# A two-layer decoder trunk: rotary keys padded with zeros to 128 rows, rotated queries of a head pair side by side

**Profile.** The page is one execution under the profiler, slowest core; times in us unless marked ns, Lnnn a source line. Parts: engine busy times, 40 slices in busy tenths (PEclk is TensorE's granted clock), DMA queues, the critical chain, the costliest instruction groups (busy, mean ns, idle before and its releaser), DMA issues.

```text
span 851.2 us, 11596 instructions
## 1 busy us (share of the span) xinstructions
PE 827.3 (97%) x4041; PEld 689.0 (81%) x4041; DVE 448.5 (53%) x589; ACT 407.5 (48%) x572; POOL 119.7 (14%) x242
## 2 busy tenths in 40 slices
PE   5999999999999999999999999999999999999994
PEld 4878888888888888888888888888877888888883
DVE  3555666655454454555446553545546455665552
ACT  4664444435554444554446544445454544544451
POOL 5400221200000010220000100100121122100221
PEclk9999999999999999999999999999999999999998
DMA  8955564566666656435576665665533435344512
GB/s 261 310 154 166 152 173 128 170 173 175 172 174 179 188 157 186 153 124 167 191 213 177 180 190 146 195 185 170 153 105 89 129 103 181 99 173 169 190 38 99
DMA packets 76649, 139.04 MB, mean 163 GB/s; under 512 B 8840, under 2 KB 13104, under 8 KB 76480
## 3 DMA queue, kind: packets, MB, share of 16 engines
q1 hardware_dynamic: 76320, 137.96, 54.4%
q10 hardware_dynamic: 288, 0.52, 0.2%
HBM read 136.37 MB, written 2.10 MB: 163 GB/s over the span
## 4 chain that ended last, share of the span: by engine, by line
PE 94%; DVE 1%; SPq 1%; DMA 1%; ACT 1%; issue 0%; POOL 0%; ACTq 0%; POOLq 0%
PE ps L1102 27%; PE ps L1104 26%; PE ps L1103 26%; PE ps L1448 2%; PE ps L1447 2%; PE ps L1123 2%; PE ps L1227 1%; DMA raw<-in_w_in_even 1%; PE ps L1416 1%; PE ps L1405 1%; SPq L263 1%; PE ps L1184 1%; PE ps L1422 0%; PE ps L1435 0%; PE ps L1436 0%; PE ps L1434 0%
## 5 line engine op out<-in xcount | busy, mean ns | idle before, releaser
L785 DVE TENSOR_TENSOR w_lo<-raw,w_hi 128x1024 fp32r<-128x1024 f32 (+1 forms) x224 | 281.3, 1256 | 297.9 <-ACT w_hi L511 292.0
L1102 PE MATMUL ps<-w_hi,a_hi 128*128 128x512 f32 (+1 forms) x1024 | 400.6, 391 | 3.7 <-DVE a_lo L810 3.2
L1104 PE MATMUL ps<-w_hi,a_lo 128*128 128x512 f32 (+1 forms) x1024 | 396.1, 387 | 0.0
L1103 PE MATMUL ps<-w_lo,a_hi 128*128 128x512 f32 (+1 forms) x1024 | 395.8, 387 | 0.0
L511 ACT ACTIVATE w_hi<-raw 128x1024 fp32r<-128x1024 f32 (+1 forms) x220 | 232.7, 1058 | 300.9 <-PE ps L1104 300.1
L1102 PEld LDWEIGHTS ps<-w_hi,a_hi 128*128 128x128 f32 x1024 | 192.7, 188 | 43.5 <-issue 3.9
L1104 PEld LDWEIGHTS ps<-w_hi,a_lo 128*128 128x128 f32 x1024 | 192.5, 188 | 38.1
L1103 PEld LDWEIGHTS ps<-w_lo,a_hi 128*128 128x128 f32 x1024 | 192.8, 188 | 35.9
L1019 DVE TENSOR_TENSOR w_lo<-raw,w_hi 128x1024 fp32r<-128x1024 f32 (+1 forms) x32 | 36.2, 1148 | 23.1 <-ACT w_hi L724 22.9
L523 ACT ACTIVATE even<-ps,rstd 128x512 f32<-128x512 f32 (+2 forms) x22 | 14.2, 645 | 38.5 <-PE ps L1104 38.5
L449 POOL TENSOR_TENSOR xs<-xs,work 128x512 f32<-128x512 f32 x7 | 12.9, 1842 | 134.0 <-ACT work L523 134.0
(11 more groups left out here) (186 smaller groups left out, 598.7 us busy)
## 6 DMA issues: line engine op xcount, KB each, us to landing
raw<-in_w_in_even SPq DMA_DIRECT2D x112, 512.0 KB, 3.7
raw<-in_w_in_odd SPq DMA_DIRECT2D x48, 512.0 KB, 3.7
raw<-in_w_out_even SPq DMA_DIRECT2D x32, 512.0 KB, 3.8
raw<-in_w_out_odd SPq DMA_DIRECT2D x32, 512.0 KB, 3.8
raw<-in_w_kv_up SPq DMA_DIRECT2D x16, 512.0 KB, 3.8
raw<-in_w_q_up SPq DMA_DIRECT2D x16, 384.0 KB, 3.4
xs<-in_x SPq DMA_DIRECT2D x6, 256.0 KB, 6.7
even<-in_final_norm SPq DMA_DIRECT2D x1, 1024.0 KB, 6.3
```

The source lines that it names most:

```text
L785: v.tensor_tensor(w_lo[:, s % RING, 0:w], raw[:, s % RAW, 0:w], w_hi[:, s % RING, 0:w].bitcast(F32), ALU.subtract).then_inc(lo_ready, 1)
L1102: m.matmul(acc, a_hi[:, k, tok], hi, start=first, stop=False)
L1103: m.matmul(acc, a_hi[:, k, tok], lo, start=False, stop=False)
L1104: ins = m.matmul(acc, a_lo[:, k, tok], hi, start=False, stop=last)
```

**Old kernel.**

| | before |
|---|---|
| three runs, us | 853.04, 853.26, 857.45 |
| median, us | 853.26 |
| span of the profiled execution, us | 851.2 |
| TensorE matmuls busy | 827.3 us, 97% |
| TensorE weight loads busy | 689.0 us, 81% |
| VectorE / ScalarE / GpSimd busy | 448.5 / 407.5 / 119.7 us |
| TensorE on the chain that ended last | 94% |
| mean granted TensorE clock | 0.995 |

**Computes.**

```python
def mla_attention(q_nope, q_rope, k_nope, k_rope, v):   # 16 heads, SEQ 256, Dn 128, Dr 64, Dv 128
    ...
    def block(args):
        qn_b, qr_b, blk = args
        q_pos = blk * Q_BLOCK + jnp.arange(Q_BLOCK)
        s = (jnp.einsum('bhqd,bhkd->bhqk', qn_b, kn)
             + jnp.einsum('bhqd,bkd->bhqk', qr_b, k_rope)).astype(jnp.float32) * scale
        s = jnp.where(key_pos[None, :] <= q_pos[:, None], s, -jnp.inf)
        p = jax.nn.softmax(s, axis=-1)
        return jnp.einsum('bhqk,bhkd->bhqd', p.astype(vh.dtype), vh)

def odd_layer(x, positions, norm_g, w_in, q_norm_g, w_q_up, kv_norm_g, w_kv_up, w_out):
    ...
    q = (rmsnorm(q_lat, q_norm_g) @ w_q_up).reshape(B, S, MLA_HEADS, MLA_NOPE_DIM + MLA_ROPE_DIM)
    q_nope = q[..., :MLA_NOPE_DIM]
    q_rope = apply_rope(q[..., MLA_NOPE_DIM:], cos[:, :, None, :], sin[:, :, None, :])
    kv = (rmsnorm(kv_lat, kv_norm_g) @ w_kv_up).reshape(B, S, MLA_HEADS, MLA_NOPE_DIM + MLA_V_DIM)
    k_nope = kv[..., :MLA_NOPE_DIM]
    v = kv[..., MLA_NOPE_DIM:]
    k_rope = apply_rope(k_rope, cos, sin)
    o = mla_attention(q_nope, q_rope, k_nope, k_rope, v)
    y = (o * jax.nn.silu(gate)) @ w_out
    return x + y
```

**Change tried.** The rotated key is written twice side by side by GpSimd (`kr_two`), so that one 128-wide transpose puts it on rows 0 to 63 and on rows 64 to 127. ScalarE copies the upper rows to the first half of `kr_z` and the lower ones to the second; the other rows stay at the zero that GpSimd wrote once. GpSimd writes the rotated queries of the two heads side by side in a buffer of their own (`qr_tok`), where one transpose per token block takes both heads (two in place of four). The rotary score product of head h then runs over 128 rows, with the queries of both heads against the key stack that is zero on the other head's rows.

```diff
-        qr_t = even[:, 6912:7424]
+        qr_t = even[:, 6912:7168]
+        qr_tok = even[:, 2048:2304].rearrange("p (t h n) -> p t h n", t=T, h=2)
+        kr_z = even[:, 2304:2816].rearrange("p (h q) -> p h q", h=2)
+        kr_two = even[:, 2816:3072].rearrange("p (t h n) -> p t h n", t=T, h=2)
...
-            def rotate(xv, m1, m2, last):
+            def rotate(xv, m1, m2, outs, last):
...
-                return lambda: g.tensor_tensor(xv, m1, m2, ALU.add).then_inc(last, 1)
+
+                def end():
+                    for out_ in outs:
+                        g.tensor_tensor(out_, m1, m2, ALU.add).then_inc(last, 1)
+                return end
...
+            g.memset(kr_z[:, :, :], 0.0).then_inc(krz_clear, 1)
+            pool.wait_ge(krz_clear, 1)
             pool.wait_ge(kr_evac, 2)
-            end = rotate(kr_tok, *mm[0], kr_roped)
+            end = rotate(kr_tok, *mm[0], [kr_two[:, :, h, :] for h in range(2)], kr_roped)
...
-                ends = [rotate(q_tok[:, :, QH * h + DH:QH * h + QH], *mm[h], q_roped) for h in range(2)]
+                ends = [rotate(q_tok[:, :, QH * h + DH:QH * h + QH], *mm[h], [qr_tok[:, :, h, :]], q_roped) for h in range(2)]
...
             def kr_turned():
                 act.wait_ge(krt_done, 1)
-                a.activation(kr_t, ps[0:ROPE, 6, 0:T * P], ACT.Copy).then_inc(krt_ready, 1)
+                act.wait_ge(krz_clear, 1)
+                for h in range(2):
+                    rows = slice(ROPE * h, ROPE * h + ROPE)
+                    a.activation(kr_z[rows, h, :], ps[rows, 6, 0:T * P], ACT.Copy).then_inc(krt_ready, 1)
...
-                a.activation(qr_t[0:ROPE, :], ps[0:ROPE, 1, :], ACT.Copy).then_inc(qt_ready, 1)
+                a.activation(qr_t, ps[:, 1, 0:T * P], ACT.Copy).then_inc(qt_ready, 1)
...
-                    pe.wait_ge(kr_roped, 1)
+                    pe.wait_ge(kr_roped, 2)
                     for t in range(T):
-                        ins = m.transpose(ps[0:ROPE, 6, P * t:P * t + P], kr_tok[:, t, :], ident[:, :])
+                        ins = m.transpose(ps[:, 6, P * t:P * t + P], kr_two[:, t, :, :].rearrange("p h n -> p (h n)"), ident[:, :])
                     ins.then_inc(krt_done, 1)
...
-                for bank, wide in ((0, DH), (1, ROPE)):
-                    for h in range(2):
-                        for t in range(T):
-                            q0 = QH * h + (0 if bank == 0 else DH)
-                            ins = m.transpose(ps[0:wide, bank, 256 * h + P * t:256 * h + P * t + P], q_tok[:, t, q0:q0 + wide], ident[:, :])
-                    ins.then_inc(qkt_done, 1)
+                for h in range(2):
+                    for t in range(T):
+                        ins = m.transpose(ps[:, 0, 256 * h + P * t:256 * h + P * t + P], q_tok[:, t, QH * h:QH * h + DH], ident[:, :])
+                ins.then_inc(qkt_done, 1)
+                for t in range(T):
+                    ins = m.transpose(ps[:, 1, P * t:P * t + P], qr_tok[:, t, :, :].rearrange("p h n -> p (h n)"), ident[:, :])
+                ins.then_inc(qkt_done, 1)
...
                         m.matmul(o, qn_t[:, 256 * h + P * t:256 * h + P * t + P], kn_t[:, kc], start=True, stop=False)
-                        ins = m.matmul(o, qr_t[0:ROPE, 256 * h + P * t:256 * h + P * t + P], kr_t[:, 0:P * (t + 1)],
-                                       start=False, stop=True)
+                        ins = m.matmul(o, qr_t[:, P * t:P * t + P], kr_z[:, h, 0:P * (t + 1)], start=False, stop=True)
                     ins.then_inc(sc_done, 1)
```

More of the change, by code:

```diff
@@ L221, in build @@
         ang_ready, trig_ready = sem("ang_ready"), sem("trig_ready")
-        kr_landed, krw_ready, kr_done, kr_out, kr_back, kr_evac, kr_roped, krt_done, krt_ready = (
-            sem(n) for n in ("kr_landed", "krw_ready", "kr_done", "kr_out", "kr_back", "kr_evac", "kr_roped", "krt_done", "krt_ready"))
+        kr_landed, krw_ready, kr_done, kr_out, kr_back, kr_evac, kr_roped, krt_done, krt_ready, krz_clear = (
+            sem(n) for n in ("kr_landed", "krw_ready", "kr_done", "kr_out", "kr_back", "kr_evac", "kr_roped", "krt_done", "krt_ready", "krz_clear"))
         rope_seq, q_roped, qkt_done, qt_ready, kt_ready = (sem(n) for n in ("rope_seq", "q_roped", "qkt_done", "qt_ready", "kt_ready"))
@@ L1453, in _ @@
             operands_transposed(0, 0)
-            pe.wait_ge(krt_ready, 1)
+            pe.wait_ge(krt_ready, 2)
             scores(0, 0)
```

**Effect.** Faster: a run takes 1.5% less time than it did.

The changed kernel takes 841.28 us (median of four runs, 840.80 to 841.70), against 855.06 us for the kernel before in the four runs beside it; the ratio is 0.9851 (95% interval 0.9829 to 0.9874). The kernel before spreads more than the changed one: of its 37 runs in this study eleven lie between 856.0 and 857.5 us and the others near 853.0, and the median of four stands between; the fourth and fifth experiment ask why. Profile against profile the spans are 851.2 and 839.8 us, 11.4 us less.

What follows compares the result with a forecast made beforehand. TensorE was taken to set the time in the odd layer's attention pairs: 1.44 plus 0.22 us saved is 1.66 a pair, 13.3 over eight, less 1.6 for waits, about 11.7, giving 841.5 us, range 838.5 to 846.5.

Steps and rivals of the forecast that it cites:

- The price of a change of row count, 0.19 us: Odd layer's attention pairs, TensorE: each change between 64- and 128-row products costs about 0.19 us, next weights not loaded ahead.
- Scores from 4.08 to 2.64 us a pair, 1.44 us less: Score products of a pair, all on 128 rows: 4 x 0.22 + 4 x 0.44 = 2.64 us instead of 4.08.
- Two transposes of 0.11 us less a pair: Query transposes on TensorE, 8 in 0.88 us: two go, 0.22 us less a pair.
- A loss of 1.6 us to the wait for GpSimd's rotation, 0.2 us in every pair: TensorE, 1.4 us earlier against the helper chain's 0.2, waits about 0.2 us a pair for rotated queries; 1.6 us off in all.
- No cost for the clear, the doubled rotation of the key and its second copy: Padded keys' clear, doubled rotation and second ScalarE copy lie in an earlier stage, hidden behind projection blocks: cost nothing.
- The other side, about 854 us: Rival: the 0.19 us belongs to operands or score bank; only transposes save, some 1.8 us. Within 0.5% overall: chance 0.06.
- The range: Whole kernel's forecast time: 838.5 to 846.5 us around 841.5 us.

Runs made afterwards that it cites:

- the fourth: Kernel before, with the first of the eight pairs alone making its four plain score products first and its four 64-row ones after: 851.94 us, ratio 0.9979.
- fifth experiment: Kernel before, nothing edited, traced a second time: 856.69 us, span 855.0 us.

**Why the prediction was right.**

The main cause of the gain is the change between products of 64 and of 128 rows on TensorE, which cost about 0.19 us each, eight times for each of eight head pairs. With the row count of the rotary products put back alone, everything else of the change in place, the kernel took 854.65 us against 853.29 for the kernel before beside it, so the gain was gone; with the old 64-row products of the kernel before merely grouped behind the plain ones, two changes a pair in place of eight, it took 844.17 us, 0.9873 of before.

*The price of a change of row count, 0.19 us.* Right. It was read from a 256-column product that took 0.63 us where 0.44 was due. Grouping took six changes away and 1.17 us of a pair's period with them, 0.195 us each. The loads fit the reason that the prediction gave, that the next weights are not loaded ahead: at a change behind a 256-column product the loads stand idle for 0.33 us and begin only with the product that they serve, and elsewhere they begin 0.11 us before it. The Trainium skill, TensorEngine Tiling (Array Packing), Key Properties, says that a change of tiling mode, not of the tile alone, makes TensorE drain. This case's traces fit that, if a 64-row product counts as another mode, which no run here shows by itself; the 0.195 us is the price that they give. The Trainium skill, TensorEngine Tiling (Array Packing), When to Use Tiling, names row tiling for a contracted length of 64 or less; no run here made two 64-row products at once.

*Scores from 4.08 to 2.64 us a pair, 1.44 us less.* Right in kind and a little small. The starts in the changed kernel are 0.22 and 0.44 us apart, with 64 of the 128 rows of each rotary key filled with zeros, so the filled rows cost nothing that could be seen. But part of the last change's price fell behind the first projection product, where the prediction stopped counting. Up to the second one it is 4.36 us before and 2.80 us now, 1.56 us less, which is eight times 0.195.

*Two transposes of 0.11 us less a pair.* Right. Making them twice again raised the pairs' period from 15.51 to 15.74 us and the kernel from 841.28 to 842.79 us; the period shows it, the times alone would not. In the first pair they bring nothing, since TensorE waits 0.87 us for VectorE ahead of its scores all the same.

*A loss of 1.6 us to the wait for GpSimd's rotation, 0.2 us in every pair.* Right in kind: TensorE now waits there, and it costs 0.13 us in each of five middle pairs. Count in each trace from the start of TensorE's value products. Before, the transposes' loads came after 15.75 us (637.50 to 653.25) and the rotation ended after 14.73 us, a slack of 1.02. In the changed kernel the rotation ends after 14.31 us (636.05 to 650.36). The helpers' chain became 0.42 us shorter, not 0.2: 0.26 of it ahead of the rotation, where VectorE had stood idle for 0.18 us until the second head's scores were there, and 0.16 on GpSimd. TensorE's own way became 1.56 us shorter, not 1.44. That leaves a wait of 0.12 us, and the loads indeed come after 14.37 us and not after 14.19. The periods say the same: without a wait 1.78 us was due a pair (1.56 and 0.22), the way to the second pair's scores, with no wait for the rotation, brought 1.77, the next five brought 1.65 each, and the last pair 1.40, where the loads stood idle 0.42 us for the rotation. Together that is about 1.0 us and not 1.6.

*What the sum left out.* Behind the last pair's scores TensorE has to transpose operands of the next projection, for which VectorE must first make the low part `a_lo`. The last pair's scores brought only 1.07 of their 1.56 us up to these transposes, and then TensorE waited 0.86 us for `a_lo` before the last weights' transposes, and the gain fell from 12.15 to 11.44 us. So 14.0 us were due (eight times 1.56 and seven times 0.22), 1.0 went to the rotation, 1.2 to the waits for `a_lo`, and 0.3 had been missing before the first scores. That leaves 11.5 us, and the spans differ by 11.4. The prediction had 13.3 less 1.6, 11.7 us. Its saving and its losses were both too small by a little, and that the sum came so close is in part luck.

*No cost for the clear, the doubled rotation of the key and its second copy.* No cost is seen. The first pair's scores start 0.32 us later, but 0.29 of that is there from the layer before on (transposes at 372.91 against 373.20), ahead of all the added work, and the same stage with the same added work began at 621.42 us in the kernel with the transposes made twice, earlier than the 621.61 us of the kernel before.

*The other side, about 854 us.* This rival fell with the run that put the row count back. Its number doesn't follow from its own terms either: 853.3 less the 1.8 us of the transposes, with part of that lost to the rotation, lies between 851.5 and 853.3 us, and the late rotated key that should make up the rest was given no price.

*The range.* The time of 841.28 us lies in the middle of it. The difference of the medians, 13.8 us, is more than the profile's 11.4 for a reason that the prediction did not have. In eleven of 37 executions the kernel before loses another 3 to 4 us. In the one of them that was traced, 3.1 us went where TensorE, after a wait of 0.88 us, makes the first pair's scores with their gaps: the granted clock goes to 0.50, that is 1.2 GHz, and by the clock of the stretches it stays there for about 6.8 us. With only the first pair's products grouped, twelve executions lay within 1.2 us of each other at 851.94 us, and none showed it. Taken over all kernels, and told by a mean granted clock of 0.992 or less, it came in 17 of 47 executions where the first pair's products alternate between 64 and 128 rows (11 of 37 of the kernel before, 6 of 10 of the changed kernel with 64-row products put back), and in none of 25 where they don't (4 of the changed kernel, 4 grouped in all pairs, 5 with the transposes made twice, 12 grouped in the first pair alone). So the change, as far as these runs show, takes away the gaps that cost 0.19 us each and with them the loss of clock that they sometimes brought. Why only some executions lose it stays open.

**What to carry to other kernels.**

Keep neighbouring matrix products on one row count: pad a short one with zeros, or group the short ones, since the zero rows cost nothing that could be seen and each change of the count cost 0.19 us here. If padding is awkward, grouping alone had most of it (844.2 of 853.3 us, against 841.3 with padding and merged transposes). And when the bounding engine gets faster, count a helper chain's slack from the event in the same cycle that starts it, and look at the waits of the weight loads and not only at those of the products: here they alone showed that the rotation of the queries now holds up TensorE. Work behind such a wait still counts in full, as the two transposes did. Then look at the ends of the loop, where the order of the work differs; here 1.2 us were lost there.

**What the hardware showed that was not expected.**

In some executions of the kernel before the clock fell after no more than a wait of 0.88 us and some 2 us of products with gaps between them. In the first pair's scores grouped without those gaps, behind the same wait of 0.88 us, it fell in none of twelve. In the execution that was traced, the fall came about 2 us after the products had begun again, not in the wait. The granted clock stood at 0.50 for about 6.8 us (from the clock of the stretches, 0.59, 0.50 and 0.77 over 3 us each), and this cost 3.1 us (20.31 us from the first pair's scores to the second's, against 17.23).

With the row count of the changed kernel put back to 64, the second head's 64-row products ran on rows 64 to 127. A change to and from them cost what it cost on rows 0 to 63: a 256-column product was followed after 0.62 to 0.63 us in either head (661.71 to 662.33 for the second, 659.62 to 660.25 for the first).
